# Hybrid encoder trunk with grouped experts: the next expert's gate and up weights asked for one step sooner than its down weights

## The diff under test

The wait for a buffer is moved into `load_expert` and split. Gate and up are asked for when `up_mm` has reached the count of tiles up to the end of the block that used the buffer; down when `y_mm` has reached the same count. The very first fill of BUF_A in a layer keeps its own wait.

```diff
-                def load_expert(buffer, e):
+                def load_expert(buffer, e, passed):
+                    sp.wait_ge(up_mm, passed)
                     load_k(buffer[0], up_rows("w_gate", e))
                     load_k(buffer[1], up_rows("w_up", e))
+                    sp.wait_ge(y_mm, passed)
                     load_f(buffer[2], e)
...
+                def tiles_to(kind, n):
+                    at = T_START + BLOCKS.index((kind, n)) + 1
+                    return base + sp.value_load(table[0:1, at:at + 1], min_val=1, max_val=MAX_TILES - 1) + 1
+
                 def block_passed(kind, n):
-                    at = T_START + BLOCKS.index((kind, n)) + 1
-                    sp.wait_ge(y_mm, base + sp.value_load(table[0:1, at:at + 1], min_val=1, max_val=MAX_TILES - 1) + 1)
+                    sp.wait_ge(y_mm, tiles_to(kind, n))
...
                     if r == 0:
                         sp.wait_ge(mixout_mm, TILES * (l + 1))
+                        load_k(BUF_A[0], up_rows("w_gate", bass.ds(res, 1)))
+                        load_k(BUF_A[1], up_rows("w_up", bass.ds(res, 1)))
+                        load_f(BUF_A[2], bass.ds(res, 1))
                     else:
-                        block_passed("r", PARTS - 1)
-                    load_expert(BUF_A, bass.ds(res, 1))
+                        load_expert(BUF_A, bass.ds(res, 1), tiles_to("r", PARTS - 1))
...
-                        block_passed("s", n - 2)
-                        load_expert((BUF_B, BUF_C)[n % 2], bass.ds(e, 1))
+                        load_expert((BUF_B, BUF_C)[n % 2], bass.ds(e, 1), tiles_to("s", n - 2))
```

## The program it belongs to

```python
def _moe(h, w_router, b_router, w_gate, w_up, w_down):
    ...
    combine = jnp.sum(jax.nn.one_hot(idx, N_EXPERTS, dtype=jnp.float32) * w_sel[..., None], -2)
    hg = jnp.einsum('btd,edf->btef', h, w_gate)     # D_MODEL 1024 -> D_EXPERT 512
    hu = jnp.einsum('btd,edf->btef', h, w_up)
    act = jax.nn.silu(hg) * hu * combine.astype(h.dtype)[..., None]
    return jnp.einsum('btef,efd->btd', act, w_down)  # 512 -> 1024
```

## Baseline

| what | before |
|---|---|
| median of 3 runs | 1579.5 us (1579.08 to 1584.23) |
| the profiled execution: its time / its span | 1576.81 us / 1575.1 us |
| TensorE matmul busy | 1267.8 us (80%) |
| VectorE busy | 700.3 us (44%) |
| ScalarE busy | 369.0 us (23%) |
| granted TensorE clock, mean | 0.904 |
| `up` products on TensorE, both buffers' tiles | 268.7 + 82.0 us |
| `down` products on TensorE | 134.9 + 42.5 us |
| bytes moved, mean rate | 351.49 MB, 223 GB/s |

### One profiled run, no edit

How to read it: one execution, slowest core, us unless ns; L and a number is a source line. 1 busy time by engine, 2 the same in 40 slices (tenths; PEclk the granted TensorE clock), 3 DMA queues, 4 the chain that set the end, 5 groups by cost and what they waited for, 6 DMA issues and landing times.

```text
span 1575.1 us, 31531 instructions
## 1 busy us (share of the span) xinstructions
PE 1267.8 (80%) x12203; PEld 708.8 (45%) x12203; DVE 700.3 (44%) x1481; ACT 369.0 (23%) x967; POOL 161.4 (10%) x254
## 2 busy tenths in 40 slices
PE   3899988779539988997679999787962998788764
PEld 1454544434425555554245455343451565445431
DVE  1389625637532222221649973463754222111218
ACT  0200134610103232233020012562010322222220
POOL 0000000000012211110200000000001212102110
PEclk8799998979669999999789999897965999999988
DMA  9976120151459989989785532005144986993882
GB/s 333 327 281 237 68 84 14 37 187 40 180 198 358 362 310 369 390 305 406 265 319 215 199 106 77 21 14 211 40 180 174 370 327 235 407 410 102 341 326 102
DMA packets 114343, 351.49 MB, mean 223 GB/s; under 512 B 8927, under 2 KB 9353, under 8 KB 114239
## 3 DMA queue, kind: packets, MB, share of 16 engines
q1 hardware_dynamic: 95406, 290.80, 48.6%
q0 software_dynamic: 14272, 46.85, 8.4%
q10 hardware_dynamic: 4560, 12.46, 2.3%
HBM read 320.80 MB, written 29.28 MB: 222 GB/s over the span
## 4 chain that ended last, share of the span: by engine, by line
PE 52%; DVE 20%; DMA 12%; ACT 6%; issue 4%; SPq 3%; ACTq 1%; DVEq 1%; POOLq 0%; POOL 0%
PE pair L1668 14%; PE pair L1462 11%; PE pair L1615 7%; PE pair L1680 6%; DVE reg_m L998 3%; DVE ring L998 3%; DMA reg_m<-h_scratch,slot_now 3%; ACT reg_m L852 2%; PE pair L1449 2%; DMA ring<-in_w_up 2%; DMA y_scratch<-reg_m 1%; PE pair L1627 1%; PE pair L1564 1%; SPq L414 1%; DMA reg_w<-in_w_ada 1%
## 5 line engine op out<-in xcount | busy, mean ns | idle before, releaser
L1668 PE MATMUL pair<-ring,reg_m 128*32 128x256 f32 x4672 | 268.7, 387 | 31.0 <-DVE reg_m L1312 24.2
L1668 PEld LDWEIGHTS pair<-ring,reg_m 128*32 128x32 f32 x4672 | 161.4, 112 | 134.7 <-issue 53.0
L1319 DVE TENSOR_TENSOR reg_m<-reg_m,pair 128x128 f32<-128x128 f32 x95 | 27.3, 288 | 373.7 <-ACT reg_m L844 370.9
L1462 PE MATMUL pair<-ring,reg_w 128*128 128x512 f32 x384 | 181.9, 622 | 5.2 <-DVE ring L966 5.2
L852 ACT ACTIVATE reg_m<-pair 32x256 f32<-32x256 f32 x380 | 142.6, 375 | 184.1 <-PE pair L1680 121.3
L1680 PE MATMUL pair<-ring,reg_m 128*32 128x256 f32 x2336 | 134.9, 379 | 22.7 <-DVE reg_m L1323 21.5
L1449 PE MATMUL pair<-reg_w,ring 128*128 128x512 f32 x256 | 117.2, 612 | 7.0 <-DMA ring<-in_w_in 4.3
L1462 PEld LDWEIGHTS pair<-ring,reg_w 128*128 128x128 f32 x384 | 73.1, 198 | 95.8 <-issue 94.1
L1615 PE MATMUL pair<-ring,reg_m 128*128 128x512 f32 x256 | 115.4, 613 | 0.0
L1680 PEld LDWEIGHTS pair<-ring,reg_m 128*32 128x32 f32 x2336 | 81.9, 110 | 70.1 <-issue 29.5
L1312 DVE STREAM_TRANSPOSE reg_m<-reg_m 128x256 f32<-128x256 f32 x95 | 58.4, 638 | 103.8 <-issue 59.9
(11 more groups left out here) (305 smaller groups left out, 1354.0 us busy)
## 6 DMA issues: line engine op xcount, KB each, us to landing
ring<-in_w_gate SPq DMA_DIRECT2D x18, 2048.0 KB, 9.2
ring<-in_w_up SPq DMA_DIRECT2D x18, 2048.0 KB, 14.0
ring<-in_w_down SPq DMA_DIRECT2D x18, 2048.0 KB, 11.7
reg_w<-in_w_gate SPq DMA_DIRECT2D x14, 2048.0 KB
reg_w<-in_w_up SPq DMA_DIRECT2D x14, 2048.0 KB
reg_w<-in_w_down SPq DMA_DIRECT2D x14, 2048.0 KB, 11.2
ring<-in_w_ada SPq DMA_DIRECT2D x12, 2048.0 KB, 13.0
ring<-in_w_in SPq DMA_DIRECT2D x10, 2048.0 KB, 10.4
```

The source lines that it names most:

```text
L1319: V.tensor_tensor(act_row[b], silu_g[b], bank(b)[:, P:2 * P], ALU.mult).then_inc(act_done, 1)
L1462: return mm(out, rows, by_k(s)[:, k, :], **flags)
L1668: ins = mm(bank(b)[q * TILE:(q + 1) * TILE, 0:2 * P].rearrange("p (s c) -> p s c", s=2), tok_t[b][:, k, :], both[:, :, c:c + P], start=(k ...
```

## Forecast, written ahead of the run

TensorE and its round trips through VectorE, not the weights, were taken to bound nearly the whole expert stage. 1579.5 us less 3.3 us for the shifted run, 0 elsewhere, gave 1576.2 us; predicted 1576 us, range 1571 to 1581.

## Measured

The edit hardly moved the run time (-0.25%).

| | before | after |
|---|---|---|
| median | 1579.95 us (20 runs, 1576.82 to 1584.39) | 1576.24 us (20 runs, 1572.70 to 1580.55) |
| ratio to before | 1 | 0.9975, 95% interval 0.9966 to 0.9983 |
| the profiled execution: time / span | 1576.81 / 1575.1 us | 1577.31 / 1575.6 us |
| granted TensorE clock, mean | 0.904 | 0.903 |

The change takes 3.7 us off the medians. The two profiled executions don't show it: that of before is faster than before's median by 3.1 us, and that of after is 1.1 us above its own. So spans can't be compared here; stages can, where they come out alike in several profiles. Lines of the kernel behind the changed ones have moved by six (`up` is L1674 now, `down` L1686).

What follows compares the result with a forecast made beforehand.

Steps and rivals of the forecast that it cites:

- The size: Second layer, seventh streamed expert: the run of transfers starts at 1316.58 instead of 1319.88 us, 3.3 us sooner.
- The gain is the shift of the run, not the two waits for weights: Second layer: the second wait still stands, so the gain is the run's shift, 3.3 us, not 6.3 + 2.6 us.
- The down weights, still asked for behind the down products, are not held up: Streamed run: the down request goes out only when gate weights have landed, long after the down products, holding nothing up.
- Up to 2.9 us more from the clock, behind a shorter wait: Second layer, 128 up products behind the 6.3 us wait took 9.91 us; a shorter wait may return up to 2.9 us.
- Elsewhere, the first layer included, no weights are waited for, so the gain is 0: Everywhere outside the one run, first layer included: TensorE waits for no weights, so sooner requests gain 0.
- The way to the slower side: Block changes: some eight token gathers landing 1 us later lose 8 us, giving 1584 us; slower by over 0.3%: chance 0.1.

## Review

### Why the prediction held, and where it did not

The prediction was 1576 us; the kernel took 1576.24 us, against 1579.95 us before, ratio 0.9975 (0.9966 to 0.9983). The total held, but two of its steps missed: what a shorter wait may give back through the clock did not reach the end, and the gain of 0 booked for the rest of the kernel hides two things that nearly cancel, a loss of 3.4 us and a gain of about as much. That the total came out so close is in part luck.

**The main cause.** 14 of the 16 experts are streamed through two buffers in turn. In the second layer the gate and up weights of the seventh streamed expert open a run of transfers in which each is asked for when an older one lands, and which ends in TensorE waiting for up weights. The change asks for them when the last up products of the buffer's old expert are through instead of the last down products, and the run with all behind it moves forward. The stage, from the up products of the sixth streamed expert to those behind the run's last wait, took 80.0 instead of 83.1 us. With only this request early it took 79.96 us, and the kernel 1576.25 against 1578.49 us, ratio 0.9988 (0.9973 to 1.0003); with all others early and this one not, 82.99 us, and the kernel took 1578.51 against 1578.49 us, ratio 0.9999 (0.9983 to 1.0014), nothing gained; with this request put one tile later, 90.47 us and 7.9 us more in all.

**The size.** The shift was forecast as 3.3 us, from the end of the last up products at 1316.58 us to the old request at 1319.88 us. It was 3.1 us. The old request went out 0.17 us behind the down products that it waited for, and the new one goes out 0.17 us behind the up products, 1322.09 against 1321.92 us; the forecast left this out of the new time.

**The gain is the shift of the run, not the two waits for weights, 6.3 and 2.6 us, that lie in it.** This held: the two waits for weights went from 6.3 and 2.6 to 3.5 and 3.9 us.

**The down weights, still asked for behind the down products, are not held up.** This held: their request went out at 1330.06 us, 8 us after that for the gate, and the down products that it waits for had ended at 1325.01 us.

**Up to 2.9 us more from the clock, behind a shorter wait.** The up products behind the shorter first wait took 8.58 instead of 9.91 us, 1.3 us less, but none of it reached the end: the next wait, for weights of the same run, grew by 1.3 us. What TensorE won inside this run of transfers it lost again at the run's end. The step missed.

**Elsewhere, the first layer included, no weights are waited for, so the gain is 0.** This step failed. That TensorE waits for no weights there says only that sooner weights bring nothing; it doesn't say that asking sooner costs nothing. In the first layer the first early request put its 4 MB ahead of ScalarE's first store of a result tile by 4.7 instead of 1.6 us. The issue of that store took 3.76 instead of 1.02 us, TensorE waited 4.7 instead of 1.8 us for the activation, its granted clock fell from 1.0 to 0.5, which is 1.2 of 2.4 GHz, and the next 32 down products took 3.64 instead of 1.93 us. These are the numbers of two profiles, and that of before was a favourable one: of the five profiles in which this request is not early, three have 2.4 to 2.9 us of idle there, and 3.29 to 3.54 us for the 32 products. With only this request early the kernel was slower by 3.4 us, ratio 1.0022 (1.0006 to 1.0038); with all early but this one it took 1570.11 and, measured again, 1572.29 us, ratios 0.9951 and 0.9962.

**The way to the slower side: token gathers that land 1 us later at eight changes of block, 8 us in all.** It did not show: from 482 to 740 us, over the changes of block of the first layer, the kernel after lagged behind the kernel before by 4.4 us at the start and by 3.9 us at the end, so nothing was lost there. The collision that was seen is another, with ScalarE's first store, and it happens once.

**What stays open.** The run's 3.1 us less the first request's 3.4 us would leave about nothing, while 3.7 us were measured. So the other early requests together must bring something. An estimate from the whole change is 4.0 us, and one from the kernel without the opening request 3.4 us; the two measurements with all early but the first give 5.3 and 1.9 us. Three stretches of the profiles point to where it is, if one sets the four profiles in which the other requests are early against the four in which they are not. From the first up products of the third block to the last down products of the first layer's stage 263.8 to 264.2 us pass, against 264.1 to 266.4 us. From the first up products of the second layer's stage to those of the sixth streamed expert it is 108.8 to 109.0 against 108.7 to 110.6 us. From the second layer's last down products to the first product that combines the experts it is 10.8 to 11.1 against 11.6 to 12.7 us. The means differ by about 1 us in each, but only in the last stretch do the ranges lie apart, there are four profiles on each side, and no run took this gain apart. That the last transfers are done sooner, and the reads of the result tiles find a freer queue, would explain the last stretch; it is not shown.

### What to carry to other kernels

Look for the transfer that opens an unbroken run of transfers ending in a wait of the busiest engine: here its end moved with the request, 3.1 us sooner and 7.4 us later for a request that went out 3.1 us sooner and 7.4 us later, whatever the single waits did. Moving the others brought about as much in all as the first of them cost. Before asking for large transfers sooner, look at what else is issued for the first time in the microseconds behind the request, since the sooner request can cost more there than it brings. A part of a change can be left out request by request, and here the kernel with one request left as it was came out 2 to 4 us below the whole change in two measurements, with intervals that overlap a little.

### What the runs showed of the hardware

- The first issue of a store by ScalarE in the loop took 0.95 to 1.88 us with the weights asked for 1.6 us ahead, and 3.65, 3.73 and 3.76 us with them asked for 4.7 us ahead, in three kernels of three. The later ones of the loop take 0.32 to 0.41 us, and so do those of the second layer from the first on.
- Beside the long issue the DMA view of the kernel after, from 471 to 473 us, shows one packet on each of the two queues that carry instructions (packets, MB, share of 16 engines):

```profile
q8 instruction: 1, 0.02, 3.4%
q14 instruction: 1, 0.01, 1.2%
```

  The kernel before has the same two between 469 and 471 us, around its short issue at 469.92 us. In the run with the shortest issue, 0.95 us from 465.40 us on, both lie between 460 and 465 us, ahead of it. That ScalarE was waiting for its instructions, and these for the weights' packets, fits the traces; no run shows it by itself. The Trainium skill, "Runtime: NRT & Kernel Launch", section "Instruction fetch mechanics", says that a branch whose target lies outside the pages held forces a fetch by DMA before execution goes on. The Trainium skill, "DMA: Bandwidth & Descriptors", section "Queues, rings and completion order", says that a DMA engine takes turns between the queues it has work for, packet by packet. By that such a fetch would have to wait for its turn among packets of the weights. The traces agree with both as far as the two packets and the longer issue go.
- TensorE's granted clock was 1.0 up to 473.5 us, 0.56 in the 2.5 us behind it, in which it did nothing, and 0.50 in the next 4 us, most of them products. Behind the idle 6.3 us of the kernel before, in the second layer, 128 up products took 9.91 us instead of the usual 7.1 us.
- Two executions of one kernel differ by several microseconds: the kernel with all requests early but the first had spans of 1573.7 and 1564.6 us in its two profiles, with stages of 284.9 and 282.7 us in the first layer's experts.
